# Casting the weights by column group, in order of first use, instead of by whole tensor

## The chip, the cores and the metric

The kernel runs on one Trainium2 chip, on all 8 of its cores. Each core takes one element of the batch (4096 tokens) and works alone: no data passes between cores, and each core reads and casts its own copy of all weights. The metric is device time in microseconds (us) of the slowest core.

## The reference

Two layers (DEPTH = 2) over x of shape (8, 4096, 1024), float32, then a final RMSNorm:

```
u = rmsnorm(h, g_mix);  z = u @ w_in            # 1024 -> 7440 columns
z = gq gk gv gr (4 x 512) | ga (16) | cx cb cc (3 x 512) | sq (512) | sk sv (2 x 128) | gates (3 x 1024)
y_gla  = chunked linear attention(gq, gk, gv, decay from ga), normed, * silu(gr)   @ w_gla_o
y_conv = (cb * causal_dwconv3(cc * cx))                                            @ w_conv_o
y_swa  = sliding-window attention(sq, sk, sv), window 128, ALiBi, sinks            @ w_swa_o
h = h + (sigmoid(gates) weighted sum of the three y) @ w_o
u = rmsnorm(h, g_ffn);  hid = causal_dwconv3(u @ w_up)     # 1024 -> 5632
h = h + (silu(hid[:2816]) * hid[2816:]) @ w_down           # 2816 -> 1024
```

All weights come as float32.

## The kernel before

The weights are float32 in DRAM, and TensorE is to multiply in bfloat16. So the program first casts every weight tensor once: a DMA issued by GpSimd (POOL) reads float32 from DRAM and writes bfloat16 to a second DRAM tensor (`w_in_bf`, `w_up_bf` and so on, `wb_d` in the code). Afterwards each use of a weight block reads it from there into one of four SBUF slots (`wring`, 128 partitions x 8 x 512 bfloat16, 1 MB) by a DMA issued by SyncE (SP), in the helper `wload`.

The cast is a loop over layers, over the seven tensors and over blocks of 128 rows. A block is taken at full width, so both sides of each DMA are one contiguous stretch of DRAM. There are 58 cast DMAs for a layer and 116 in all: 8 for `w_in`, 4 for each of the three branch outputs, 8 for `w_o`, 8 for `w_up`, 22 for `w_down`. Each tensor of each layer has one `Buf`, the object that carries dependencies, and with it one semaphore. `wsrc` builds the source of a load and names that `Buf`, so that the first load of any block of `w_in` waits until all 8 DMAs of that tensor and layer have landed.

The computation then goes over 8 tiles of 512 tokens, and within a tile over the two layers; hidden state, running GLA state and the convolution halos stay in SBUF. So there are 16 passes of a layer. One pass, in program order: the norm; a slot `wsm` filled by six narrow DMAs (the 16 `ga` columns, four copies of 64 `sk` columns, 128 `sv` columns); the projections for `ga`, `sk`, `sv`, `sq`; the short convolution (`cx`, `cb`, `cc`), which begins for each chunk with a POOL copy of two halo columns into a float32 buffer `pbuf`, which VectorE (DVE) then fills; the GLA part (`gv`, `gq`, `gk`, `gr`); attention; the gate projections, the branch outputs, `w_o`; the second norm, `w_up` with its convolution, `w_down`. A pass loads 14 blocks of 1 MB of `w_in`, the narrow ones apart, 3 + 3 blocks of 0.5 MB of the branch outputs, 2 MB of `w_o`, 10 blocks of 1 MB and 2 of 0.5 MB of `w_up`, and 4 blocks of 1 MB and 2 of 0.75 MB of `w_down`: 35.5 MB.

Order. `Prog.op` records each operation with its predecessors. `Prog.schedule` lets a planner with fixed costs reorder the streams of PE, ACT and DVE by program order among the ready ones; POOL and SP keep program order exactly. All casts are recorded ahead of the first tile, so on POOL's queue every cast DMA is issued before the first halo copy. On SP's queue come 12 constants, four loads of x, the six narrow loads and then the block loads. `resolve` turns predecessors into semaphore waits; all DMA issues carry the line of `Prog.dma` (L161), and the waits ahead of them L390 and L392.

Output goes out in four DMAs a tile, each with a `Buf` (and a semaphore) of its own, 32 in all.

Of the kernel before, what the change touches and what calls it, by code (L numbers as in the profile page):

```python
# [16 lines left out]
D = 1024  # L17
DIN = 7440
DFF = 2816
# [458 lines left out]
def build_nc(S, L, final_norm=True, dbg=None, stage=None):  # L478
# [4 lines left out]
    def dram(name, shape, dt, kind="ExternalInput"):  # L483
        return nc.dram_tensor(name, list(shape), dt, kind=kind).ap()

    x_d = dram("x", [S, D], F32)
    out_d = dram("out", [S, D], F32, kind="ExternalOutput")
    wspec = {"w_in": (D, DIN), "w_gla_o": (512, D), "w_conv_o": (512, D), "w_swa_o": (512, D),
             "w_o": (D, D), "w_up": (D, 2 * DFF), "w_down": (DFF, D)}
    w_d = {k: dram(k, [L, r, c], F32) for k, (r, c) in wspec.items()}  # L490
    wb_d = {k: dram(k + "_bf", [L, r, c], BF16, kind="Internal") for k, (r, c) in wspec.items()}
# [16 lines left out]

    with ExitStack() as st:
        P = Prog(nc, st)  # L510

        def chk(n):
            P.mark(n)
            if stage is not None and stage == n:
                raise _Stop()

        def sb(name, shape, dt):
            return st.enter_context(nc.sbuf_tensor("s_" + name, list(shape), dt))
# [8 lines left out]
        def chunked(name, n, cols, dt):  # L527
            t = sb(name, [128, n, cols], dt)
            return t, [V(t[:, i, :], [Buf("%s%d" % (name, i))]) for i in range(n)]

        hT_t, hT = chunked("hT", 8, NT, F32)
        uT_t, uT = chunked("uT", 8, NT, BF16)
# [7 lines left out]
        for l in range(L):  # L540
            t = sb("Vr%d" % l, [128, 5, 128], BF16)
# [4 lines left out]
        for i in range(2):  # L546
            t = sb("Sbf%d" % i, [128, 9, 128], BF16)
# [52 lines left out]
        def _body():  # L600
            for dst, src in ((identf, identf_d), (identb, identb_d), (onesf, onesf_d), (tri, tri_d), (gmask, gmask_d),
                             (swab, swab_d), (gv, gv_d), (glag, glag_d), (convw, convw_d), (fconvw, fconvw_d),
                             (sinks, sinks_d), (walpha, walpha_d)):
                P.dma(dst, V(src, []))
            P.memset("pool", epsb, EPS)
            P.memset("pool", gaaug, 1.0)
            P.memset("pool", halo_all[0], 0.0)
            P.memset("pool", halo_all[1], 0.0)
            for l in range(L):
# [5 lines left out]

            chk(1)
            wbuf = {}
            order = ["w_in", "w_gla_o", "w_conv_o", "w_swa_o", "w_o", "w_up", "w_down"]
            for l in range(L):
                for k in order:  # L620
                    r, c = wspec[k]
                    b = Buf("%s_bf%d" % (k, l))
                    wbuf[(k, l)] = b
                    for r0 in range(0, r, 128):
                        P.dma(V(wb_d[k][l, r0:r0 + 128, :], [b]), V(w_d[k][l, r0:r0 + 128, :], []), queue="pool", nowaw=True)

            chk(2)
            def wsrc(k, l, r0, nk, c0, ncol):
                ap = wb_d[k][l, r0 * 128:(r0 + nk) * 128, c0:c0 + ncol].rearrange("(kc p) n -> p kc n", p=128)
                return V(ap, [wbuf[(k, l)]])  # L630

            def wload(k, l, r0, nk, c0, ncol):
                slot = wring()
                P.dma(slot[:, 0:nk, 0:ncol], wsrc(k, l, r0, nk, c0, ncol), final=(stage in (61, 62)))
                return slot
# [5 lines left out]
            def rms_stats(srcs, nparts_scale, ring=None):  # L641
                pst = (ring or pspool)()
                n = len(srcs)
                for i, s in enumerate(srcs):
                    sq = fpool()
                    P.act(sq[:, 0:NT], s, AF.Square)
                    P.mm(pst, onesf, sq[:, 0:NT], start=(i == 0), stop=(i == n - 1))
                ln = fpool()
                P.act(ln[:, 0:NT], pst, AF.Ln, bias=epsb, scale=nparts_scale)
                r = fpool()  # L650
                P.act(r[:, 0:NT], ln[:, 0:NT], AF.Exp, scale=-0.5)
                return r
# [13 lines left out]
            for t in range(NTILES):  # L666
                tok0 = t * NT
                for tb in range(4):
                    xs = scpool()
                    P.dma(xs, V(x_d[tok0 + tb * 128: tok0 + (tb + 1) * 128, :], []))  # L670
                    for half in range(2):
                        pt = pspool()
                        for cc in range(4):
                            c = half * 4 + cc
# [7 lines left out]
                for l in range(L):  # L682
# [6 lines left out]
                    gring = mixring  # L689
                    wsm = wring()  # L690
                    P.dma(wsm[:, :, 0:16], wsrc("w_in", l, 0, 8, 2048, 16), nowaw=True)
                    for g in range(2):
                        for d2 in range(2):
                            P.dma(wsm[:, :, 16 + g * 128 + d2 * 64: 16 + g * 128 + (d2 + 1) * 64],
                                  wsrc("w_in", l, 0, 8, 4112 + g * 64, 64), nowaw=True)
                    P.dma(wsm[:, :, 272:400], wsrc("w_in", l, 0, 8, 4240, 128), nowaw=True)
                    pga = gring()
                    for kc in range(8):
                        P.mm(pga[0:16, :], wsm[:, kc, 0:16], uT[kc], start=(kc == 0), stop=(kc == 7))
                    P.copy("act", gaaug[0:16, :], pga[0:16, :])  # L700
                    ltok = []
                    for tb in range(4):
# [262 lines left out]
                    for pg in range(6):  # L965
                        npair = 4 if pg < 5 else 2
                        wa = wload("w_up", l, 0, 8, pg * 512, npair * 128)
                        wb = wload("w_up", l, 0, 8, DFF + pg * 512, npair * 128)
                        for pi in range(npair):
                            c = pg * 4 + pi  # L970
# [16 lines left out]
                    for mgp in range(2):  # L987
                        banks = [pspool() for _ in range(4)]
                        for (k0, nk) in ((0, 8), (8, 8), (16, 6)):
                            wd = wload("w_down", l, k0, nk, mgp * 512, 512)  # L990
                            for m4 in range(4):
                                for kk in range(nk):
                                    k = k0 + kk
# [8 lines left out]
                if final_norm:  # L1002
                    r = rms_stats(hT, 1.0 / D)
# [8 lines left out]
                for tb in range(4):  # L1012
                    xo = scpool()
                    for half in range(2):
                        pt = pspool()
                        for cc in range(4):
                            c = half * 4 + cc
                            P.tr(pt[:, cc * 128:(cc + 1) * 128], ofm[c][:, tb * 128:(tb + 1) * 128], identf)
                        P.copy("act" if half == 0 else "dve", xo[:, half * 512:(half + 1) * 512], pt)
                    P.dma(V(out_d[tok0 + tb * 128: tok0 + (tb + 1) * 128, :], [Buf("out%d_%d" % (t, tb))]), xo, final=True)  # L1020

        try:
            _body()
        except _Stop:
            pass
# [47 lines left out]
```

How the kernel before makes its waits and increments, by code:

```python
                def body(eng):  # L387
                    for X in self.streams[e]:
                        for Y in X.waits:
                            eng.wait_ge(self.esem[Y.eng], Y.signo)
                        for (s, v) in X.dma_waits:
                            eng.wait_ge(s, v)
                        ins = X.fn(eng)
                        if X.is_dma:
                            ins.then_inc(X.sem, 16)
                        elif X.signal:
                            ins.then_inc(self.esem[e], 1)
                    if e == "sp":
                        for X in self.final_dma:
                            eng.wait_ge(X.sem, X.sem_val)
```

## Time and profile before

| | us |
|---|---|
| median of 2 runs | 7182.84 (7181.79 to 7183.89) |
| the profiled execution, time | 7162.13 |
| its slowest core (core 1), span | 7160.6 |
| spans of the 8 cores | 7120.9 to 7160.6 |
| PE busy | 5643.8 (79%) |
| DVE busy | 3244.0 (45%) |
| ACT busy | 3140.4 (44%) |
| POOL busy | 1132.7 (16%) |
| mean granted TensorE clock | 0.896 |

The profile page is of core 1. A busy engine is one that executes instructions; waits and the issue of DMAs on SP do not count. PE is TensorE's matmuls, PEld its weight loads, SPq SyncE's own queue. "DMA share" is the mean busy share of the core's 16 DMA engines. The queue `q0 software_dynamic` carries the DMAs that POOL issues (the casts), `q1 hardware_dynamic` those that SP issues; a packet, or record, is what one DMA engine moves at a time. Bytes are counted at the destination, so a cast of 2 KB of float32 counts 1 KB.

### The profile page before, as it was taken

The page shows a single profiled execution, that of the slowest core. Times are in us where ns is not written, and L with a number is a line of the kernel's source. Part 1 is how long each engine was busy: PE and PEld are TensorE (multiplying, and loading weights), DVE is VectorE, ACT ScalarE, POOL GpSimd, SP SyncE. Part 2 cuts the span into 40 slices and gives each one's busy share as a digit, 9 for nine tenths or more (in the row PEclk, how much of TensorE's full clock was granted, in tenths as well). Part 3 has the DMA queues.
Part 4 walks back from the last instruction along what each step waited for, and adds up shares of the span by engine and source line. Part 5 has one row for each costly group of instructions (what it writes and reads, how often), then busy time and mean ns, then how long its engine had stood idle before and what let it go on. Part 6 is the DMA issues. An engine that isn't in the chain of part 4 may idle for free.

```text
span 7160.6 us, 90210 instructions; the slowest of 8 cores (7120.9 to 7160.6 us)
## 1 busy us (share of the span) xinstructions
PE 5643.8 (79%) x26368; PEld 2556.5 (36%) x26368; DVE 3244.0 (45%) x5728; ACT 3140.4 (44%) x5953; POOL 1132.7 (16%) x2110
## 2 busy tenths in 40 slices
PE   0000898988988898888988898888988898888988
PEld 0000443343433433343433434343434334343433
DVE  0000464635445464534555454534545454534546
ACT  0000554525454554535454453535554453535554
POOL 3000030301112030201212030201212030201202
PEclk9555998989988998989999898989999898989999
DMA  9999242332323242332423232332323233332323
GB/s 122 112 111 118 76 137 74 124 93 91 113 81 120 71 134 75 101 110 81 127 81 117 77 120 85 101 114 83 113 78 123 85 117 92 100 114 78 112 72 121
DMA packets 724642, 725.58 MB, mean 101 GB/s; under 512 B 113777, under 2 KB 712305, under 8 KB 720642
## 3 DMA queue, kind: packets, MB, share of 16 engines
q1 hardware_dynamic: 718914, 644.23, 29.4%
q0 software_dynamic: 5248, 75.57, 9.4%
q8 instruction: 226, 3.70, 0.2%
q14 instruction: 254, 2.08, 0.1%
HBM read 778.52 MB, written 92.34 MB: 122 GB/s over the span
## 4 chain that ended last, share of the span: by engine, by line
PE 54%; DVE 17%; another core or an unknown queue 9%; issue 8%; ACT 6%; DMA 4%; POOL 1%; DVEq 0%; ACTq 0%; SPq 0%; POOLq 0%
PE ps L170 52%; DVE s_fpool L238 11%; ACT s_fpool L198 3%; DVE s_arena L211 2%; PE ps L174 1%; DMA s_scpool<-x 1%; ACT s_ppool L198 1%; DVE s_Sst L238 1%; DVE s_Sbf L206 1%; PE psbf L174 1%; POOL s_arena L211 1%; DMA s_wring<-w_gla_o_bf 1%; DMA s_wring<-w_swa_o_bf 1%; DMA out<-s_scpool 1%
## 5 line engine op out<-in xcount | busy, mean ns | idle before, releaser
L170 PE MATMUL ps<-s_uT,s_wring 128*128 128x512 bf16 (+1 forms) x12672 | 3248.9, 395 | 860.5 <-DMA s_wring<-w_in_bf 502.2
L170 PEld LDWEIGHTS ps<-s_uT,s_wring 128*128 128x128 bf16 (+1 forms) x12672 | 1215.8, 100 | 2561.4 <-issue 1363.6
L170 PE MATMUL ps<-s_arena,s_wring 128*128 128x512 bf16 x5376 | 1286.5, 380 | 87.8 <-POOL s_arena L211 20.4
L238 DVE SCALAR_TENSOR_TENSOR s_fpool<-s_fpool,s_fconvw 128x512 f32<-128x512 f32 x1408 | 1043.8, 751 | 134.3 <-ACT s_fpool L198 56.5
L170 PEld LDWEIGHTS ps<-s_arena,s_wring 128*128 128x128 bf16 x5376 | 516.8, 98 | 769.3 <-issue 205.4
L198 ACT ACTIVATE s_fpool<-ps 128x512 f32<-128x512 f32 x768 | 433.1, 598 | 764.3 <-PE ps L170 533.2
L198 ACT ACTIVATE s_fpool<-s_fpool 128x512 f32<-128x512 f32 x968 | 600.4, 629 | 103.1 <-DVE s_fpool L238 77.4
L204 ACT COPY s_fpool<-ps 128x512 f32<-128x512 f32 x768 | 447.5, 583 | 291.9 <-PE ps L170 255.7
L198 ACT ACTIVATE s_fpool<-s_hT 128x512 f32<-128x512 f32 x320 | 190.1, 627 | 864.7 <-DVE s_hT L211 864.0
L198 ACT ACTIVATE s_fpool<-ps,s_fconvw 128x512 f32<-128x512 f32 x704 | 481.5, 689 | 180.7 <-DVE s_arena L211 152.1
L211 DVE TENSOR_TENSOR s_fpool<-ps,s_sigb 128x512 f32<-128x512 f32 x384 | 252.2, 688 | 608.5 <-ACT s_sigb L198 364.2
L206 POOL COPY s_halo_f<-s_fpool 128x2 f32<-128x2 f32 x704 | 345.2, 490 | 1018.8 <-ACT s_fpool L204 1018.8
L211 DVE TENSOR_TENSOR s_fpool<-ps,s_fpool 128x512 f32<-128x512 f32 x64 | 44.2, 691 | 1019.6 <-PE ps L170 799.8
L170 PE MATMUL ps<-s_fpool,s_onesf 128*128 128x512 f32 x768 | 413.4, 659 | 14.8 <-ACT s_fpool L198 14.7
L211 DVE TENSOR_TENSOR s_hT<-ps,s_hT 128x512 f32<-128x512 f32 x256 | 168.8, 688 | 560.7 <-PE ps L170 560.7
L211 POOL TENSOR_TENSOR s_arena<-s_fpool 128x512 bf16<-128x512 f32 x192 | 243.3, 1267 | 1002.9 <-DVE s_Sbf L206 449.6
L206 POOL COPY s_fpool<-s_halo_f 128x2 f32<-128x2 f32 x704 | 310.3, 441 | 147.4 <-PE ps L170 146.8
L174 PE MATMUL ps<-s_identf,s_scpool 128*128 128x128 f32 x256 | 57.6, 403 | 300.8 <-DMA s_scpool<-x 300.7
L238 DVE SCALAR_TENSOR_TENSOR s_uT<-s_hT,s_gv,s_fpool 128x512 bf16<-128x512 f32 x256 | 172.5, 746 | 242.8 <-ACT s_fpool L198 242.8
L204 ACT COPY s_gaaug<-ps 16x512 f32<-16x512 f32 x16 | 9.2, 574 | 598.3 <-PE ps L170 598.3
L211 DVE TENSOR_TENSOR s_arena<-s_fpool 128x512 bf16<-128x512 f32 x352 | 243.8, 693 | 58.1 <-ACT s_fpool L198 19.0
L198 ACT ACTIVATE s_ppool<-s_scpool,s_small 128x256 bf16<-128x256 f32 x512 | 258.7, 505 | 8.6 <-DVE s_small L227 5.5
(89 smaller groups left out, 4814.8 us busy)
## 6 DMA issues: line engine op xcount, KB each, us to landing
s_wring<-w_in_bf SPq DMA_DIRECT2D x224, 1024.0 KB, 6.1
s_wring<-w_up_bf SPq DMA_DIRECT2D x160, 1024.0 KB, 6.5
s_wring<-w_down_bf SPq DMA_DIRECT2D x64, 1024.0 KB, 6.5
s_wring<-w_o_bf SPq DMA_DIRECT2D x32, 1024.0 KB, 6.8
w_in_bf<-w_in POOLq DMA_DIRECT2D x16, 1860.0 KB, 247.9
s_wring<-w_down_bf SPq DMA_DIRECT2D x32, 768.0 KB, 4.8
w_up_bf<-w_up POOLq DMA_DIRECT2D x16, 1408.0 KB, 403.3
s_scpool<-x SPq DMA_DIRECT2D x32, 512.0 KB, 4.3
```

What stands on the lines that cost most here:

```text
L170: return self.op("pe", lambda e: e.matmul(out.ap, lhsT.ap, rhs.ap, start=start, stop=stop), reads=lhsT.bufs + rhs.bufs, writes=out.bufs, d ...
L174: return self.op("pe", lambda e: e.transpose(out.ap, in_.ap, ident.ap), reads=in_.bufs + ident.bufs, writes=out.bufs, dur=110.0)
L198: return self.op("act", lambda e: e.activation(out=out.ap, in_=in_.ap, func=func, **kw), reads=reads, writes=writes, dur=d, tab=_act_set(f ...
L204: return self.op("act", lambda e: e.copy(out.ap, in_.ap), reads=in_.bufs, writes=out.bufs, dur=180.0 + n / 1.2)
L206: return self.op(eng, lambda e: e.tensor_copy(out.ap, in_.ap), reads=in_.bufs, writes=out.bufs, dur=d)
L211: return self.op(eng, lambda e: e.tensor_tensor(out=out.ap, in0=in0.ap, in1=in1.ap, op=op), reads=in0.bufs + in1.bufs, writes=out.bufs, dur=d)
L238: return self.op("dve", lambda e: e.scalar_tensor_tensor(out=out.ap, in0=in0.ap, scalar=sc, in1=in1.ap, op0=op0, op1=op1), reads=reads, wr ...
```

## The change

The casts are cut into blocks of columns instead of blocks of rows. One DMA now takes all rows (1024; 512 for the branch outputs; 1024, 1024 and 768 for `w_down`) of at most 512 columns, so a row's share is a stretch of at most 2 KB of float32 and 1 KB of bfloat16, and successive rows lie apart in DRAM. The casts are issued in the order in which a pass uses the blocks, layer 0 before layer 1: 16 DMAs for `w_in`, 6 for the branch outputs, 2 for `w_o`, 12 for `w_up`, 6 for `w_down`, 42 for a layer and 84 in all. In place of one `Buf` for a tensor there are nine groups for a layer: A (`ga`, `sk`, `sv`, `sq`), B (`cx`, `cb`, `cc`), C (`gv`, `gq`, `gk`, `gr`), D (gates), E (branch outputs), F (`w_o`), G and H (two parts of `w_up`), I (`w_down`). A load waits for its group. The bytes cast are the same.

Two smaller edits: the `ga` projection multiplies with 128 columns of the slot `wsm` instead of 16 and fills 128 rows of PSUM, of which 16 are read as before; and the output DMAs share four `Buf`s (one for each position in the tile) instead of having 32, so that an output DMA waits for that of the tile before.

```
+        outbufs = [Buf("outb%d" % i) for i in range(4)]
...
-            order = ["w_in", "w_gla_o", "w_conv_o", "w_swa_o", "w_o", "w_up", "w_down"]
+            def wgroup(k, l, r0, c0):
+                if k == "w_in":
+                    if c0 < 2048:
+                        g = "C"
+                    elif c0 < 2064:
+                        g = "A"
+                    elif c0 < 3600:
+                        g = "B"
+                    elif c0 < 4368:
+                        g = "A"
+                    else:
+                        g = "D"
+                elif k in ("w_gla_o", "w_conv_o", "w_swa_o"):
+                    g = "E"
+                elif k == "w_o":
+                    g = "F"
+                elif k == "w_up":
+                    cc_ = c0 if c0 < DFF else c0 - DFF
+                    g = "G" if cc_ < 1536 else "H"
+                else:
+                    g = "I"
+                key = (g, l)
+                if key not in wbuf:
+                    wbuf[key] = Buf("wbf_%s%d" % (g, l))
+                return wbuf[key]
+
+            def cast(k, l, r0, nr, c0, nc_):
+                b = wgroup(k, l, r0, c0)
+                P.dma(V(wb_d[k][l, r0:r0 + nr, c0:c0 + nc_], [b]), V(w_d[k][l, r0:r0 + nr, c0:c0 + nc_], []),
+                      queue="pool", nowaw=True)
+
             for l in range(L):
-                for k in order:
-                    r, c = wspec[k]
-                    b = Buf("%s_bf%d" % (k, l))
-                    wbuf[(k, l)] = b
-                    for r0 in range(0, r, 128):
-                        P.dma(V(wb_d[k][l, r0:r0 + 128, :], [b]), V(w_d[k][l, r0:r0 + 128, :], []), queue="pool", nowaw=True)
+                for (c0, nc_) in ((2048, 16), (4112, 256), (3600, 512),
+                                  (2064, 512), (2576, 512), (3088, 512),
+                                  (1024, 512), (0, 512), (512, 512), (1536, 512)):
+                    cast("w_in", l, 0, D, c0, nc_)
+                for b_ in range(3):
+                    for mgp in range(2):
+                        cast("w_in", l, 0, D, 4368 + b_ * 1024 + mgp * 512, 512)
+                for mgp in range(2):
+                    for k in ("w_gla_o", "w_conv_o", "w_swa_o"):
+                        cast(k, l, 0, 512, mgp * 512, 512)
+                for mgp in range(2):
+                    cast("w_o", l, 0, D, mgp * 512, 512)
+                for pg in range(6):
+                    npair = 4 if pg < 5 else 2
+                    cast("w_up", l, 0, D, pg * 512, npair * 128)
+                    cast("w_up", l, 0, D, DFF + pg * 512, npair * 128)
+                for mgp in range(2):
+                    for (k0, nk) in ((0, 8), (8, 8), (16, 6)):
+                        cast("w_down", l, k0 * 128, nk * 128, mgp * 512, 512)
...
-                return V(ap, [wbuf[(k, l)]])
+                return V(ap, [wgroup(k, l, r0, c0)])
...
-                        P.mm(pga[0:16, :], wsm[:, kc, 0:16], uT[kc], start=(kc == 0), stop=(kc == 7))
+                        P.mm(pga, wsm[:, kc, 0:128], uT[kc], start=(kc == 0), stop=(kc == 7))
...
-                    P.dma(V(out_d[tok0 + tb * 128: tok0 + (tb + 1) * 128, :], [Buf("out%d_%d" % (t, tb))]), xo, final=True)
+                    P.dma(V(out_d[tok0 + tb * 128: tok0 + (tb + 1) * 128, :], [outbufs[tb]]), xo, final=True)
```

## Rows read from the trace of the kernel before

**Rows 1.** The page, 40 equal slices of the span (179 us each).

```profile
PE   0000898988988898888988898888988898888988
...
PEclk9555998989988998989999898989999898989999
DMA  9999242332323242332423232332323233332323
```

**Rows 2.** Stretches: us; busy us of PE, PEld, DVE, ACT, POOL; PEclk; DMA share; GB/s.

```profile
10.00:704.00 694.00, 17.39 (x48) 10.16 (x48) 8.16 (x12) 9.21 (x15) 52.53 (x109) 0.64 1.00 113
...
706.70:1079.00 372.30, 337.90 (x1608) 151.57 (x1608) 192.07 (x342) 188.10 (x360) 70.47 (x125) 0.95 0.37 110
1079.00:1457.00 378.00, 338.74 (x1609) 151.63 (x1608) 197.15 (x350) 190.82 (x363) 67.90 (x124) 0.95 0.30 93
...
742.00:915.00 173.00, 146.52 (x795) 69.71 (x794) 87.79 (x193) 97.43 (x209) 15.49 (x22) 0.93 0.22 65
```

**Rows 3.** Waits on PE up to 760 us: total us, times, longest us.

```profile
PE ps L170 <- DMA s_wring<-w_in_bf: 501.4, 1, 501.4
PE ps L174 <- DMA s_scpool<-x: 186.3, 4, 154.2
```

**Rows 4.** SP's queue in order of time: start us, us, issues.

```profile
7.36 161.97 SPq L161 DMA_DIRECT2D s_scpool<-x  x4
169.44 538.74 SPq L161 DMA_DIRECT2D s_wring<-w_in_bf  x9
...
750.30 0.36 SPq L161 DMA_DIRECT2D s_wring<-w_in_bf  x1
753.97 0.36 SPq L161 DMA_DIRECT2D s_wring<-w_in_bf  x1
```

**Rows 5.** Issues on SP before 700 us: ns min/median/max, first and last start us.

```profile
L161 SPq DMA_DIRECT2D s_wring<-w_in_bf x7: 582/110026/154942, 169.4 to 696.8; - x7
```

**Rows 6.** The page's DMA queues (packets, MB, share) and issues (KB each, us to landing).

```profile
q1 hardware_dynamic: 718914, 644.23, 29.4%
q0 software_dynamic: 5248, 75.57, 9.4%
...
s_wring<-w_in_bf SPq DMA_DIRECT2D x224, 1024.0 KB, 6.1
...
out<-s_scpool SPq DMA_DIRECT2D x32, 512.0 KB, 2.7
...
s_wring<-w_in_bf SPq DMA_DIRECT2D x64, 128.0 KB, 3.9
```

**Rows 7.** The same view up to 700 us.

```profile
s_wring<-w_in_bf SPq DMA_DIRECT2D x4, 128.0 KB, 348.5
```

**Rows 8.** POOL in order of time: start us, us, what, idle before it.

```profile
5.68 4.23 POOL L161 DMA_DIRECT2D w_in_bf<-w_in  x8
...
51.23 11.12 POOL L161 DMA_DIRECT2D w_down_bf<-w_down  x22
199.54 0.18 POOL L206 COPY s_fpool<-s_halo_c 128x2 f32<-128x2 f32 x1 [137.19 <-PE ps L170]
742.98 0.18 POOL L206 COPY s_halo_c<-s_fpool 128x2 f32<-128x2 f32 x1 [543.25 <-DVE s_fpool L211]
```

**Rows 9.** Cast issues on POOL: ns min/median/max, first and last start; time to landing.

```profile
L161 POOL DMA_DIRECT2D w_down_bf<-w_down x44: 692/892/1091, 23.3 to 61.3; - x44
L161 POOL DMA_DIRECT2D w_in_bf<-w_in x16: 518/780/848, 5.7 to 37.3; - x16
...
DMA to landing us min/median/max: 25.8/340.1/643.7
```

**Rows 10.** DVE in order of time, the first instructions after 698 us.

```profile
742.09 0.69 DVE L211 TENSOR_TENSOR s_fpool<-ps,s_fpool 128x512 f32<-128x512 f32 x1 [529.70 <-PE ps L170]
```

**Rows 11.** PE in order of time, after 698 us.

```profile
706.71 3.57 PE L170 MATMUL ps<-s_uT,s_wring 128*16 128x512 bf16 x8 [501.44 <-DMA s_wring<-w_in_bf]
...
763.69 3.62 PE L170 MATMUL ps<-s_uT,s_wring 128*128 128x512 bf16 x16
```

**Rows 12.** Matmuls and weight loads from the slots: ns min/median/max, first and last start.

```profile
L170 PE MATMUL ps<-s_uT,s_wring x12672: 376/379/634, 706.7 to 7096.6; 128*128 128x512 bf16 x196, 128*16 128x512 bf16 x2
```

**Rows 13.** Waits on SP's queue, whole span: total us, times, longest us.

```profile
SPq L392 <- DMA out<-s_scpool: 14.7, 14, 2.0
```

## The prediction

> **What bounds the kernel now.** I read the page by slices first. PE is idle in the first four slices and busy at eight or nine tenths in each of the 36 others, while the DMA row is the reverse: full for four slices, then two to four tenths [rows 1]. So there are two regimes, and the change touches only the first. The stretches put numbers on it: from 10 to 704 us the DMA engines are busy all the time, and PE works 17 of 694 us; each of the two following passes of a layer takes 372 and 378 us with the DMA engines at 0.30 to 0.37 [rows 2]. The waits name what PE lacks: 501.4 us in one wait for a load from `w_in_bf`, and before it 186.3 us for x [rows 3].
>
> Next I asked why a load of x or of a few columns takes so long. SP issued its four x loads over 162 us and its next nine DMAs over 539 us [rows 4]; single issues of the narrow loads held SP for 110 to 155 us [rows 5]. The same narrow load of 128 KB that lands in 3.9 us later took 348.5 us here [rows 6, 7]. The casts go in 5,248 records, 328 for each of 16 DMA engines; SP's six narrow loads are 1,024 stretches of 32 to 256 bytes each, so 6,144, or 384 for an engine. Served in turn, one of each queue, a narrow record waits for one cast record of 16 to 30 KB (75.57 MB over 5,248 less the completion marks), some 2 to 4 us. So the narrow loads end when the casts run out: PE starts at 706.71 [rows 11]. The casts of layer 0's `w_in` were ready long before; the last cast landed near 705 us, its issue at 61.3 and 643.7 to landing [rows 9].
>
> **The change, part by part.** The sum is made against the profiled execution (7162.1; the span is 7160.6); the median of the runs is 20.7 us above it, and differences carry over.
>
> (1) Narrow loads and x are no longer behind big records. 75.57 MB in 694 us is 108.9 GB/s [rows 2, 6], 6.8 GB/s an engine, so a record of 1 KB takes about 0.15 us (9.4% of 16 engines' 7160.6 us over 75.57 MB gives 142 ns per KB). The x loads then land by some 30 us. Group A is 192 records per engine at the head of the casts, of which 64 are tiny: ready near 35 us. The 384 narrow records take 384 x (0.15 + 0.02), some 65 us. PE can begin near 100 us instead of 706.7.
>
> (2) What is late next is POOL. Its queue keeps program order, and all casts stand ahead of the first halo copy. Before, the 116 issues were over at 62.4 us and the halo copy came at 199.5 without waiting for casts [rows 8]. DVE's first instruction of the convolution writes over the buffer that this copy fills; it ran at 742.09 [rows 10], 35 us of PE work after the start. That is as far as a pass gets without POOL. Now each engine has 2,506 records for a layer (w_in 16 x 65, branches 6 x 33, w_o 2 x 65, w_up 12 x 65, w_down 2 x (65 + 65 + 49), counting one completion mark per DMA), 5,012 in all against 328. Does POOL get rid of 5,012 as it did of 328? The trace has POOL ahead by about 300 records and no more. Bounds: if it can be ahead by just 300, POOL is free when 94% are done; if it can be ahead without limit, near 60 us. The time of an issue rose from 518 ns to 1091 ns with no jump [rows 9], so 300 is not the limit; SP's issues show that an issuer is held when the engines do not drain [rows 5]. I take a thousand: three times what is shown, and nearer the end that a row speaks for. The last thousand records are layer 1's w_down and 642 of its 780 of w_up, 5.8 + 9.5 MB, a fifth of the bytes.
>
> The Trainium skill, "DMA: Bandwidth & Descriptors" (SWDGE vs HWDGE vs iDMA), says that such DMAs' descriptors are written to rings in an SBUF carveout, and a descriptor has 16 B (Terms); "SBUF — State Buffer" (the size table) gives the carveout 16 KiB of each partition. An estimate from these pages: 1,024 descriptors a ring, POOL free at 80%. No row here shows the ring full.
>
> (3) How fast do the casts go in 1 KB records? The same bytes at the same rate is 694 us. Lower bound of the price: none, or slightly below, since the engines were never idle between records, share 1.00 [rows 2], and small records may mix better. Upper bound from the nearest rows: SP's records average 896 bytes and cost 46.9 ns each (29.4% of 16 x 7160.6 us over 718,914), small against 142, so even one whole such record of overhead gives 1.33. I take 1.03, nearest to "the bytes set it". Then the casts last 715 us, and POOL is free at 10 + 0.80 x 715 = 582 us.
>
> (4) So the convolution resumes at 582 instead of 742: 160 us earlier.
>
> (5) The last fifth of the casts, some 145 us alone, now lies beside computation. A 1 MB load is 64 records per engine; in turn with cast records of 1 KB it takes 64 x (0.146 + 0.047) = 12.3 us against 6.1 [rows 6]. In the pass before, the first use of `gq` came at 763.69 [rows 11], 21.6 us after the convolution's start, and the slots came free for `gq` and `gk` only at 750.30 and 753.97 [rows 4], 8 and 12 us after that start. `gq` would be just in time and `gk` some 11 us late; after them the pass takes 65 GB/s [rows 2], one block each 16 us, with four slots of lead. One record for one record: 15 us. If two cast records go for each of SP's, 21.5 us a block: about 30. I take 30, since 1 KB records may well go in pairs, and since the planner's order stays made for early weights.
>
> (6) Costs taken as nothing. The `ga` matmul: 8 matmuls of 512 columns in 3.57 us [rows 11] with a weight load of 16 columns; with 128 columns they are like all others at 379 ns [rows 12]; 16 times 8 of them, below 1 us either way. The shared output buffers: 28 more waits on SP for a DMA that lands in 2.7 us [rows 6] and is a pass of two layers old; waits of that kind cost 14.7 us in total now on a queue that runs ahead [rows 13]. Group waits: layer 0's casts are done at about half the time, 350 us, before anything past the convolution runs; layer 1's by 740 or so, and its pass starts at 582 + 337 = 919. The 84 issues themselves are fewer than 116. PE's clock: it starts the restart at 0.5 as before, 2 us.
>
> Sum: 160 - 30 - 2 = 128 us less: 7034 for this execution, **7055** for the median, 1.8% less.
>
> **The rivals.**
>
> *Loads starve to the end, or POOL is ahead by 300 only.* If several cast records go for each of SP's, `gq` and `gk` come only when the casts run out, near 725; with 300 records ahead POOL is free at 682. Either way the gain is 30 to 60 us: 7120 to 7155. For: the whole wait of before is such starvation. Against: there it was one for one. The page of the skill on DMA (Queues, rings and completion order) says that an engine drains a packet, typically 9 to 17 descriptors, before it changes queues; by that a 1 MB load beside the casts would take 87 to 162 us, an estimate from the page, and this rival would hold. The trace has it one record for one, but only with records of 16 KB and up.
>
> *Small records are dear: slower than before.* The place is the cast queue itself, the price the time of a 1 KB record at scattered addresses (2 KB read, 1 KB written, 14 to 30 KB apart), the end POOL's release. It costs time from 712 us for POOL (742 - 30), which is 172 ns a KB, 1.26 times my rate without the 1.03; beyond 2% from 856 us, 1.52 times. At 1.6 times POOL is free at 898: 7183 + 156 + 30 = 7370. For: no cast with short rows stands in the trace, and the short SP records took far more time per byte. Against: the engines' share is 1.00 whether records are big or tiny.
>
> *POOL is never held.* Then PE starts near 100 us and loads set the pace: 35.5 MB x 12.3 us = 437 us for each of two passes instead of 372 and 378. The second ends at 974 instead of 1457: 483 us less, 6700. For: no row shows a full queue. Against: it takes fifteen times as many records ahead as shown.
>
> *The change does nothing that counts:* the release happens to fall where the wait was, 7183 within 20.
>
> **How the numbers follow.** Chances: forecast 0.50 (7005 with records at 0.97 and one for one, 7095 at 1.1 and two for one), starved or short queue 0.20, dear records 0.17, never held 0.08, nothing 0.05. The range leaves out "never held" (0.08) and the dearer part of the third (0.12): 6985 to 7240. A difference of 2%, 144 us, is about what a measurement of this kernel tells from no change; the border at 7039 goes through the forecast's own range, slightly below its middle. Faster by more: 0.27 + 0.08 = 0.35. Slower by more: 0.15 of the 0.17. Within 2%: 0.50.
>
> **What would show it.** POOL's timeline: cast issues at under 1 us each for the first ten or so, then held, the last at 550 to 620 us. PE: `ga` matmuls near 100 us, then one long wait from about 140 us that ends in DVE and POOL, not in a load. Queue q0: some 80,000 packets, the same 75.57 MB and about the same share, 9.4 to 10%. A first load of `gk` that lands in 12 to 22 us. From two passes on, the same pace as before. If q0's share is 14% or more, step 3 is wrong; if POOL's last issue comes by 100 us, step 2; if PE's long wait after the halo copy is for `w_in_bf`, step 5.

## The result, and the profile after

The changed kernel takes 7156.98 us (median of 15 runs, 7137.28 to 7694.61), against 7295.83 us (14 runs, 7153.61 to 7947.72) for the kernel before in the same series. Both medians hold runs in which one die ran at a lower clock; the comparison leaves them out and gives a ratio of 0.9968 (95% interval 0.9953 to 0.9984), some 23 us less. The forecast was 128 us less: the sign was right, the size more than five times too large, and the likeliest case did not come.

The page by slices, to be held against [rows 1]: PE, the granted clock and the DMA engines.

```profile
PE   2000798988988898988988898888988898887988
...
PEclk6555899989998998989999898989998898989999
DMA  9999342332323242332423242332423232332323
```

PE now does some work in the first slice and is idle in the next three. The DMA engines are still full for four slices. So the start was indeed brought forward, and nothing came after it. The stretches say how much (us; busy us of PE, PEld, DVE, ACT, POOL; clock; DMA share; GB/s; the last column against 113 in [rows 2]):

```profile
10.00:200.00 190.00, 57.29 (x200) 25.94 (x200) 8.16 (x12) 19.75 (x36) 16.02 (x23) 0.64 1.07 133
200.00:700.00 500.00, 0.00 (x0) 0.00 (x0) 0.00 (x0) 0.00 (x0) 38.34 (x53) 0.50 1.03 107
...
722.00:1093.00 371.00, 311.73 (x1464) 138.13 (x1464) 197.58 (x350) 180.15 (x343) 69.51 (x126) 0.92 0.40 107
```

PE waited for SP's narrow loads until 126.3 us (77.6 us, the second line below) and then did 40 of these 57 us of work by 200 us; the wait of 501.4 us for a load [rows 3] has become one of 531.3 us for DVE:

```profile
PE ps L170 <- DVE s_fpool L211: 533.2, 3, 531.3
PE ps L170 <- DMA s_wring<-w_in_bf: 120.8, 6, 77.6
PE ps L174 <- DMA s_scpool<-x: 30.1, 3, 17.5
```

DVE waited for POOL (in order of time, the first instruction of the convolution, against 742.09 in [rows 10]):

```profile
722.26 0.69 DVE L211 TENSOR_TENSOR s_fpool<-ps,s_fpool 128x512 f32<-128x512 f32 x1 [666.41 <-POOL s_fpool L206]
```

And POOL was still placing casts. Its timeline, core 1, with its pauses in square brackets; [rows 8] is what it was before:

```profile
5.68 11.47 POOL L161 DMA_DIRECT2D w_in_bf<-w_in  x15
38.98 0.76 POOL L161 DMA_DIRECT2D w_in_bf<-w_in  x1 [21.83 <-issue]
...
70.98 0.61 POOL L161 DMA_DIRECT2D w_swa_o_bf<-w_swa_o  x1 [28.20 <-issue]
...
127.48 2.97 POOL L161 DMA_DIRECT2D w_up_bf<-w_up  x4 [54.40 <-issue]
213.71 4.45 POOL L161 DMA_DIRECT2D w_up_bf<-w_up  x6 [83.26 <-issue]
...
681.15 1.42 POOL L161 DMA_DIRECT2D w_down_bf<-w_down  x2 [33.74 <-issue]
719.80 2.16 POOL L161 DMA_DIRECT2D w_down_bf<-w_down  x3 [37.23 <-issue]
721.96 0.20 POOL L206 COPY s_fpool<-s_halo_c 128x2 f32<-128x2 f32 x1
```

This timeline gives two rules. Fifteen casts go out in one burst: 15 x 65 = 975 records for each DMA engine, and a sixteenth would make 1,040. So the queue holds between 975 and 1,039 records, about the thousand of the prediction's second step. The second rule is in the ends of the pauses. The landings of core 1, by semaphore (worked out from the trace's semaphore records: the last landing of each group, and when POOL went on):

```
group of layer 0     A       B       C       D       E       F       G
last landing         38.6    70.6    127.1   213.3   242.7   271.9   330.1
POOL goes on         38.98   70.98   127.48  213.71  243.10  272.23  330.50
```

Every pause ends 0.3 to 0.4 us after a *whole group* has landed, all 16 pauses on all 8 cores. The counts agree: behind the burst, 230 records went out after A (195 back, 182 needed), 163 after B, 260 after C, 390 after D. Room comes back by semaphore, not by DMA. The two rules together pin the size: the 84 casts went out in 17 bursts (15, 6, 3, 4, 6, 3, 2, 7, 6, 5, 6, 3, 4, 6, 3, 2, 3), the same on all cores, and counting records with room given back by whole groups, only a queue of 1,010 to 1,023 records gives these 17 numbers. The last three casts of layer 1 need 3,989 records back; groups A to F of layer 1 bring the count to 3,874, G to 4,264; G's last landing was at 719.4.

The queues' totals, against [rows 6]:

```profile
q1 hardware_dynamic: 718914, 644.23, 29.4%
q0 software_dynamic: 80192, 75.57, 10.0%
```

For the other experiments this table is of use: medians over the eight cores of the profiled execution, with the spread where it matters, in us. "Held" is the time from the first convolution instruction to the second pass's `ga` copy.

```
kernel           ga copy   last cast placed   conv. starts   2nd ga copy   held   casts end
before             710       61.3              740.7          1087.3       346.0    705
after              123      694.3 (675-721)    695.2          1069.6       372.7    781
edits_only         711       61.3              740.5          1088.2       347.1    706
own_sem            110      664.5 (647-687)    665.5          1048.0       378.8    783
half_ring          126      701.5 (687-706)    702.4          1074.6       374.0    762
layer1_later       122      (see there)        315.4           760.1       441.3   1066
just_in_time       109      (see there)        169.5           723.5       555.8    986
small_in_a_row     227      726.6 (692-741)    727.5          1100.8       373.6    784
```

The convolution started 45 us earlier, and 27 of these were given back in the pass that followed; 18 us at the second `ga` copy is about what the runs show. (From the third `ga` copy to the fourth it is 380 us before and 382 after: nothing changes there.)

### The profile page after: what moved, and what is told of

Its sections match the earlier page's. It is cut to its first block, busy times and chain, and to the rows that moved or that the text cites. A ratio compares the mean times of both kernels' runs of the same rounds, so it can differ in the third digit from the quotient of the medians.

```text
span 7157.6 us, 90194 instructions; the slowest of 8 cores (7088.8 to 7157.6 us)
## 1 busy us (share of the span) xinstructions
PE 5640.4 (79%) x26368; PEld 2559.0 (36%) x26368; DVE 3243.7 (45%) x5728; ACT 3141.8 (44%) x5953; POOL 1137.7 (16%) x2078
## 4 chain that ended last, share of the span: by engine, by line
PE 53%; DVE 17%; issue 17%; ACT 6%; DMA 4%; POOL 2%; DVEq 0%; ACTq 0%; SPq 0%; POOLq 0%
PE ps L170 51%; DVE s_fpool L238 11%; ACT s_fpool L198 3%; DVE s_arena L211 1%; PE ps L174 1%; DVE s_Sst L238 1%; ACT s_ppool L198 1%; DVE s_Sbf L206 1%; DMA s_scpool<-x 1%; PE psbf L174 1%; POOL s_arena L211 1%; DMA s_wring<-w_conv_o_bf 1%; DMA out<-s_scpool 1%; DVE s_scpool L211 1%; DMA s_wring<-w_gla_o_bf 1%
## 5 line engine op out<-in xcount | busy, mean ns | idle before, releaser
L170 PE MATMUL ps<-s_uT,s_wring 128*128 128x512 bf16 x12672 | 3245.7, 394 | 1014.3 <-DVE s_fpool L211 531.3
L170 PEld LDWEIGHTS ps<-s_uT,s_wring 128*128 128x128 bf16 x12672 | 1218.4, 100 | 2712.3 <-issue 1516.2
L198 ACT ACTIVATE s_fpool<-s_fpool,s_convw 128x512 f32<-128x512 f32 x64 | 46.2, 722 | 673.4 <-DVE s_fpool L211 673.4
L211 POOL TENSOR_TENSOR s_fpool<-s_fpool 128x512 f32<-128x512 f32 x128 | 139.6, 1091 | 702.4 <-DVE s_fpool L211 702.4
```

What stands on the lines that cost most here:

```text
L170: return self.op("pe", lambda e: e.matmul(out.ap, lhsT.ap, rhs.ap, start=start, stop=stop), reads=lhsT.bufs + rhs.bufs, writes=out.bufs, d ...
L198: return self.op("act", lambda e: e.activation(out=out.ap, in_=in_.ap, func=func, **kw), reads=reads, writes=writes, dur=d, tab=_act_set(f ...
L211: return self.op(eng, lambda e: e.tensor_tensor(out=out.ap, in0=in0.ap, in1=in1.ap, op=op), reads=in0.bufs + in1.bufs, writes=out.bufs, dur=d)
```

## The experiments

**edits_only: the two small edits alone.**

```
+        outbufs = [Buf("outb%d" % i) for i in range(4)]
...
-                        P.mm(pga[0:16, :], wsm[:, kc, 0:16], uT[kc], start=(kc == 0), stop=(kc == 7))
+                        P.mm(pga, wsm[:, kc, 0:128], uT[kc], start=(kc == 0), stop=(kc == 7))
...
-                    P.dma(V(out_d[...], [Buf("out%d_%d" % (t, tb))]), xo, final=True)
+                    P.dma(V(out_d[...], [outbufs[tb]]), xo, final=True)
```

> The kernel before with the two small edits alone (ga projection with 128 columns, four shared output buffers). My theory: they cost and bring nothing; ratio 1.000, start of the ga matmuls at 706 to 707 us, first DVE instruction of the convolution at 738 to 742 us as before. Rival: the 0.3% that the whole change gained is theirs (fewer output semaphores, fuller weight loads); then ratio 0.997 with the same start.

Measured: ratio 1.0018 (0.9988 to 1.0048); `ga` and convolution start as before (table). The small edits do nothing that can be measured; the result is the casts'.

**own_sem: a semaphore for each cast.** Instructions and order of every engine are unchanged; only the number of `Buf`s differs.

```
-                key = (g, l)
-                if key not in wbuf:
-                    wbuf[key] = Buf("wbf_%s%d" % (g, l))
-                return wbuf[key]
...
-                b = wgroup(k, l, r0, c0)
+                b = Buf("wb_%s_%d_%d_%d" % (k, l, r0, c0))
+                wbuf.setdefault((k, l), []).append((r0, r0 + nr, c0, c0 + nc_, b))
```

> The changed kernel with a semaphore for each of the 84 cast DMAs instead of one for a group; instructions and their order are the same. Theory 'ring': POOL can be ahead by about 1,023 records per DMA engine, and gets the room of a group's records back only when the group's semaphore is complete (in the changed kernel each pause of POOL ends 0.4 us after the last landing of a group). With own semaphores the last cast goes out when 5,012 - 1,023 = 3,989 records are done, the second DMA of layer 1's w_up instead of the sixth: 640 to 675 us instead of 675 to 721 us over the cores, and POOL's pauses become many short ones. The time falls by 20 to 40 us against the changed kernel. Rival 'slowest engine': the groups don't matter, POOL follows the slowest DMA engine; then the last issue stays at 675 to 721 us.

Measured: ratio 0.9939 (0.9919 to 0.996), 0.29% below the changed kernel's ratio, about 21 us; the two intervals overlap a little, but the second `ga` copy came 21.6 us earlier as well (table). POOL's timeline (core 7) has 60 pauses instead of 16. (Sixteen casts fit into its first burst because the first of them, 16 columns wide, had landed at 16.3 us, 0.7 us ahead of the sixteenth.)

```profile
5.68 12.22 POOL L161 DMA_DIRECT2D w_in_bf<-w_in  x16
17.81 0.70 POOL L161 DMA_DIRECT2D w_gla_o_bf<-w_gla_o  x1
25.75 0.62 POOL L161 DMA_DIRECT2D w_conv_o_bf<-w_conv_o  x1 [7.24 <-issue]
...
83.26 0.75 POOL L161 DMA_DIRECT2D w_up_bf<-w_up  x1 [10.75 <-issue]
94.76 0.75 POOL L161 DMA_DIRECT2D w_up_bf<-w_up  x1 [10.76 <-issue]
...
685.94 1.42 POOL L161 DMA_DIRECT2D w_down_bf<-w_down  x2 [7.79 <-issue]
687.35 0.20 POOL L206 COPY s_fpool<-s_halo_c 128x2 f32<-128x2 f32 x1
```

So grouping cost 30 us of POOL's release (694.3 to 664.5), as the ring theory had it. But 80% of the bytes had moved by 603 us. The remaining 60 us are another cause, the rival's: a DMA has landed only when the slowest of 16 engines has done its share. The semaphore records show it directly. The last cast can go out when the second cast of layer 1's `w_up` is back. This one DMA's 16 landings, one for each engine, came at (medians of the eight cores) 577.6 for the first, 604.3 on average, 632.0 for the fifteenth and 663.5 us for the last; POOL placed its last cast at 664.5. The engines on average were where the sum had them, and the slowest was 60 us behind.

**half_ring: half the descriptor space.**

```
-    nc = bass.Bass("TRN2", target_bir_lowering=False)
+    nc = bass.Bass("TRN2", target_bir_lowering=False, dynamic_dma_scratch_size=8192)
```

> The changed kernel with half the SBUF space for POOL's DMA descriptors (8 KiB of each partition instead of 16). Theory 'ring': 7 casts (455 records) go out at once instead of 15 (975), and the last one waits until 5,012 - 511 = 4,501 records are back, by groups the whole of layer 1's second part of w_up: 725 to 762 us instead of 675 to 721. The passes then start 40 us later than in the changed kernel, at about the time of the kernel before. Rival: POOL's lead is set by something else (a count of DMAs in flight, which would be 15 again); then nothing moves.

```profile
5.70 5.52 POOL L161 DMA_DIRECT2D w_in_bf<-w_in  x7
40.05 2.25 POOL L161 DMA_DIRECT2D w_in_bf<-w_in  x3 [28.84 <-issue]
...
659.75 0.75 POOL L161 DMA_DIRECT2D w_down_bf<-w_down  x1
702.16 3.58 POOL L161 DMA_DIRECT2D w_down_bf<-w_down  x5 [41.66 <-issue]
705.74 0.20 POOL L206 COPY s_fpool<-s_halo_c 128x2 f32<-128x2 f32 x1
```

Seven casts at once (455 records), and the last burst when group H of layer 1 had landed (701.8 on this core): the count and the group rule hold to the microsecond (the 18 bursts, the same on all cores, fit only a queue of 489 to 519 records). The time that I gave did not: the last cast was placed at 687 to 706 us, not 725 to 762, and the one run took 7158.6 us. With 512 records less of lead POOL had to wait for one group more of layer 1, H instead of G, and it was held only 7 us longer than in the changed kernel. The landings say why. From the first to the last of the last 16 landings of H of layer 1 it is 3 to 5 us here, and of G 8 to 17 us; in the changed kernel it is 22 to 61 us for H and 27 to 67 us for G (from 653 to 719 on core 1); in the kernel before, whose queue is never full, 8 to 12 us for layer 1's w_up. I read it so: the queue is a queue *for each engine*. Where it is deep and full of small records, a fast engine runs ahead, by up to the queue's depth, and the slowest decides when a group is back; a shallow queue holds the fast ones back. So the lead that a deep queue gives is mostly eaten by the drift that it permits. That halving the queue holds the engines together is shown by these two kernels; what makes one slower was not tried.

**small_in_a_row: small records without scatter.** The kernel before, with its contiguous casts cut into records of 2 KB read and 1 KB written.

```
-        X = self.op(queue, lambda e: e.dma_start(out=out.ap, in_=in_.ap), ...
+        X = self.op(queue, lambda e: e.dma_start(out=out.ap, in_=in_.ap, **({"max_dma_last_dim": last} if last else {})), ...
...
-  ... queue="pool", nowaw=True)
+  ... queue="pool", nowaw=True, last=2048)
```

> The kernel before with its casts cut into records of 2 KB read and 1 KB written that follow each other in DRAM (whole rows, whole-tensor semaphores, order as before). It parts the size of the records from their scatter. If size is what makes the DMA engines drift apart, the last 16 landings of a big tensor spread by 20 to 60 us as in the changed kernel (8 us in the kernel before); if scatter does, they stay within 10 us. Ring theory: 4,724 records for each engine, POOL free when layer 1's w_up has landed, 655 to 700 us. Casts end at 705 us if bytes set the rate. Time within 1% of the kernel before.

Its faster run of two took 7180.5 us, beside 7179.2 for the fastest of the kernel before on that chip. The casts end at 784 us (759 to 789), like the changed kernel's 781 and unlike 705: size, not scatter, makes the casts longer. The last 16 landings of `w_up` spread over 13 to 31 us in layer 0 (336 to 367 on core 1) and 3 to 30 us in layer 1, between the kernel before (8 to 12) and the groups G of the changed one (21 to 43 and 27 to 67): size alone lets the engines drift, and for the whole of the drift it is not shown. POOL is free at 727, a little later than expected, on the landing of layer 1's `w_up` at 725.8 (core 1). The convolution so starts 13 us earlier than in the kernel before; the other 32 of the changed kernel's 45 us come with the columns, their order and their groups, which were not parted. The `ga` copy at 227 us, 63 us behind the landing of `w_in` at 164, shows small records alone removing the starvation of SP's narrow loads.

**layer1_later: only layer 0's casts ahead of the first tile.** The changed kernel, with

```
+            def casts_of(l):
...
+            casts_of(0)
...
                     chk(13)
+                    if t == 0 and l == 0:
+                        casts_of(1)
```

> The changed kernel, with layer 1's 42 casts moved on POOL's queue from ahead of the first tile to the start of the w_down stage of the first pass. Theory 'ring': at the start POOL has 2,506 records to place, and is free when 1,483 are back, by groups the first part of w_up: 307 to 330 us, so the convolution of the first pass starts there instead of at 690 us and the second pass's ga copy comes near 700 us instead of 1055 to 1093. But at w_down POOL is held once more, by 1,483 records of layer 1, so the second pass's convolution waits until 900 to 940 us. Net 170 to 200 us less than the changed kernel, ratio to the kernel before about 0.97. Rival: what holds the first pass is the load of weights beside the casts, then the first pass ends hardly earlier (ga copy of the second after 950 us).

Core 3's POOL:

```profile
315.83 2.17 POOL L161 DMA_DIRECT2D w_down_bf<-w_down  x3 [56.45 <-issue]
317.99 0.20 POOL L206 COPY s_fpool<-s_halo_c 128x2 f32<-128x2 f32 x1
...
654.79 11.23 POOL L161 DMA_DIRECT2D w_in_bf<-w_in  x15
...
979.12 2.16 POOL L161 DMA_DIRECT2D w_down_bf<-w_down  x3 [51.38 <-issue]
981.27 0.20 POOL L206 COPY s_fpool<-s_halo_c 128x2 f32<-128x2 f32 x1
```

The convolution starts at 304 to 340 us where 307 to 330 was expected, and POOL is held a second time until 919 to 981. That moves the start of the convolution by 380 us with one edit of order: program order on POOL's queue is what held it. Its fastest run took 7031.6 us, beside 7179.2 for the fastest of the kernel before on that chip, 0.979 where about 0.97 was expected; no interval was obtained. The second pass's `ga` copy came at 760, not 700, so that "held" is 95 us longer than before (441 against 346). Of these, 58 to 67 us (61.5 on core 3) are one wait of PE at the end, from 696 to 757 us on core 3, for the second pass's narrow loads: their source, group A of layer 1, is cast only from 655 us on and landed at 680, and 384 narrow records then took their turns beside the other casts. What the pass itself lost beside the tail of layer 0's casts is some 33 us, near the 27 of the changed kernel. The expectation had left this wait out.

**just_in_time: the casts spread between the stages.** own_sem, with a list of casts and `issue_to(n)`: 15 ahead of the first tile; in the first pass up to 26 after the convolution, 36 after GLA, 42 after attention, 49 to 67 from w_o to w_down; in the second 72, 78, 84.

```
+            def issue_to(n):
+                while done[0] < min(n, len(todo)):
+                    cast_now(*todo[done[0]])
+                    done[0] += 1
...
                     chk(6)
+                    issue_to((26, 72)[l] if t == 0 else 0)
```

> Own semaphores, and the casts spread over POOL's queue: 15 ahead of the first tile, the others between the stages of the first two passes, each at a point where the ring should have room. Theory: what held the passes back in the changed kernel is only that POOL's program order has all 84 issues ahead of the first halo copy. Then the convolution starts near 150 to 170 us instead of 690 to 720, the first two passes run at the pace of the loads beside the casts (430 to 450 us each instead of 372 and 378), and the time is about 6700 us, ratio 0.935. Rival 'the casts set the pace': casts and loads share the DMA engines, the casts last until 850 to 950 us, and passes that wait for them gain only 150 to 250 us: ratio 0.965 to 0.98.

Measured: ratio 0.9551 (0.9521 to 0.9582), 6848 us median: the version that beats both. The convolution starts at 169.5 us. But the first pass takes 616 us between the first two `ga` copies, where 430 to 450 was expected. The queues of core 1 from 100 to 700 us (packets, MB, share of 16 engines), and loads (KB, us to landing):

```profile
q0 software_dynamic: 52286, 50.03, 74.6%
q1 hardware_dynamic: 37808, 36.90, 27.6%
...
s_wring<-w_in_bf SPq DMA_DIRECT2D x13, 1024.0 KB, 27.9
s_wring<-w_up_bf SPq DMA_DIRECT2D x10, 1024.0 KB, 35.1
```

The engines are full. SP's records cost more than they do over the whole span of the kernel before (27.6% of 16 x 600 us over 36.90 MB is 72 ns a KB, against 52 from [rows 6]), the casts take the rest, and a 1 MB block needs 28 to 35 us to land, against 6. On core 1 PE waited some 170 us of this pass for loads of weights (49 for `w_up_bf`, 47 for `w_down_bf`, 35 for `w_in_bf`, the rest for the branch outputs and `w_o_bf`). Both theories hold a part: with the casts out of POOL's way the convolution starts where it was said, and from there on shared DMA time sets the pace.

**layer1_paced: layer 1's casts begin at the first pass's w_up.** As just_in_time, with 42 casts through attention, 42 + 2 for each group of w_up, 57 at w_down, then 68, 78, 84.

```
-                    issue_to((26, 72)[l] if t == 0 else 0)
+                    issue_to((26, 68)[l] if t == 0 else 0)
...
-                    issue_to((49, 84)[l] if t == 0 else 0)
+                    issue_to((42, 84)[l] if t == 0 else 0)
...
-                        issue_to(49 + 2 * pg if t == 0 else 0)
+                        issue_to(42 + 2 * pg if t == 0 else 0)
...
-                    issue_to(67 if t == 0 else 0)
+                    issue_to(57 if t == 0 else 0)
```

> As just_in_time, but layer 1's casts go out only from the first pass's w_up stage on (15 by its w_down stage, the rest in the second pass). In just_in_time the DMA engines were full from 100 to 700 us and the first pass took 615 us, since layer 1's casts ran beside it. Theory 'shared DMA time': with layer 0's casts alone (half of 671 us) and the loads of a pass (35.5 MB at 47 ns a KB, 108 us) the first pass is bound by 445 us: second ga copy at 560 to 610 us, third at 1040 to 1100 instead of 1170 to 1205, time near 6720, ratio 0.94. Rival 'total work': the same casts and loads have to be moved in any case, so the third ga copy stays near 1190 and the time at 6850.

Its fastest run took 6860.1 us, beside 7179.2 for the fastest of the kernel before on that chip, 0.956, about the ratio of just_in_time; no interval was obtained. The stages can be read on cores 2 to 5, whose next pass took its usual 380 to 384 us: second `ga` copy at 675 to 696 us (713 to 733 in just_in_time; 560 to 610 expected), third at 1174 to 1205 (1169 to 1206 in just_in_time; 1040 to 1100 expected). What the first pass gains, the second gives back, and the third copy comes where the rival, total work, had it, near 1190. (The 47 ns in the expectation is the time of a record; a KB takes 52.)

## Why the prediction was wrong

(1) *Narrow loads and x*: right in the main. x was in SBUF before 50 us, `ga` at 126 on core 1 where "near 100" was said, and 501 us of waiting for a load became 78 us.

(2) *POOL's queue* is the step that failed. That POOL would be held by its own casts and be the next wait was right, and so was the thousand (1,010 to 1,023 by the bursts). The estimate from the Trainium skill, "SBUF — State Buffer" (the size table) and "DMA: Bandwidth & Descriptors" (Terms; SWDGE vs HWDGE vs iDMA), was 1,024; the trace agrees but for the last one to 14 records, and half_ring's 489 to 519 are half of it as nearly. The time of release was not right: 582 us said, 694 measured (median of cores; 720 on the profiled one). Three parts: 25 us because 80% of the bytes had moved only by 607 us, not 582; 30 us because room comes back by whole semaphores (own_sem); some 57 us because a landing is the slowest engine's, and the engines drift apart (own_sem's releasing DMA: 604 us on average, 663.5 for the last engine; half_ring's H within 3 to 5 us against 22 to 61). The sum took the queue as one count, drained evenly, and gave back record by record. None of the three was in the rivals as such; "POOL is ahead by 300 only" had the release at 682 and the time at 7120 to 7155, and lay nearest for a cause that is not the true one.

(3) *The rate of small records*: 1.03 was taken, and 1.03 is what queue q0 shows from 200 to 700 us, where the casts have the engines to themselves: 53.41 MB, against 55.03 before. The rest of the delay of the bytes is from the first 200 us, where SP's records took their turns and the casts moved 16.8 MB after 10 us, against 20.3 before; the sum had no term for that. To the end the casts took 770 us instead of 694, 1.11, part of it drift.

(4) and (5) *160 us earlier, 30 given back*: 45 earlier and 27 given back. The second term was near in size, in part by luck: it was worked out for a tail of 145 us of casts, and the tail was 75 us (722 to 797 on core 1). PE's waits for `w_in_bf` after the release were 19.1 us (11.2 for the longest, at 754.8, the `gq` projection). In its mechanism it was too optimistic, and only the short tail hid that: from 128 to 190 us, three loads were in the air together, and 4.25 MB moved in 62 us, 14.6 us a MB (two for one would be 21.5, one for one 12.3), but each took 51 us to land:

```profile
q0 software_dynamic: 4904, 4.93, 73.2%
q1 hardware_dynamic: 4221, 4.25, 30.5%
```

4,904 packets of casts (completion marks among them) beside 4,221 of SP's: nearly one for one. Beside the narrow loads it is one for one still more plainly: 242 packets of casts and 242 of SP's from 210 to 250 us in the kernel before, where a cast's packet has 18 KB on average, and 1,982 and 1,975 from 60 to 80 us in the changed one, where it has 1 KB. So a record was a turn, with 1 KB as with 16 KB and more. The Trainium skill, "DMA: Bandwidth & Descriptors" (Queues, rings and completion order), says that an engine drains a packet, typically of 9 to 17 descriptors, before it changes queues; that does not show here.

(6) *Taken as nothing*: right (edits_only).

Among the rivals, the price that the third gives for POOL's release at 712 us is miscounted: 1.26 times 142 ns is 180 ns a KB, not 172. Nothing else rests on it.

## What to carry to other kernels

A DMA issued by POOL takes a place in a queue of about a thousand records for each DMA engine, and POOL's own instructions stand behind it: count the records of all DMAs ahead of the first POOL instruction that somebody waits for, and put in program order no more than the queue holds. Finer dependencies on the reader's side bring little while the issuer is held: here the whole change brought the start of the convolution 45 us forward and the end some 23 us, and issuing the casts behind the work that needs POOL, each with its own semaphore, bought some 300 us more. When room is to come back soon, give each DMA its own semaphore, and expect the landing of the slowest engine, not the mean.

## What the runs showed of the hardware

- POOL's queue held 1,010 to 1,023 records for each DMA engine and gave room back in whole semaphore groups, 0.3 to 0.4 us after a group's last landing (128 pauses of 128); with one semaphore a DMA it came in steps of one DMA.
- Halving the space (8 KiB) made the first burst 7 casts instead of 15, the last 16 landings of the two groups of layer 1's `w_up` 3 to 17 us apart instead of 22 to 67, and the release only 7 us later.
- Records of 1 KB instead of 16 to 30 KB: 1.03 times the time per byte with the engines to themselves (scattered records); the whole cast phase 1.11 times as long, in order or scattered alike.
- SP's records and the casts' take turns one for one at both sizes (242 beside 242, 1,982 beside 1,975): 384 turns of an engine took over 500 us behind big records, and about 60 to 90 us behind small ones.
